# Making the low half of a weight block one step earlier in layers 2 and 4

**Profiler page.** How to read it: one execution, slowest core, us unless ns; L and a number is a source line. 1 busy time by engine, 2 the same in 40 slices (tenths; PEclk the granted TensorE clock), 3 DMA queues, 4 the chain that set the end, 5 groups by cost and what they waited for, 6 DMA issues and landing times.

```text
span 2370.3 us, 36051 instructions
## 1 busy us (share of the span) xinstructions
PE 2299.2 (97%) x14146; PEld 1883.6 (79%) x14146; DVE 1363.8 (58%) x2477; ACT 1077.0 (45%) x2066; POOL 34.5 (1%) x40
## 2 busy tenths in 40 slices
PE   8999999999889999999999999999999999999999
PEld 6658878777857998877667788888888887798888
DVE  5454433333646767577886334634434789756776
ACT  4443422222545555545556423522323765655543
POOL 0300000000100000000000000000000000000000
PEclk9999999999999999999999999999999999999999
DMA  8573333333365555355554332233232222254654
GB/s 296 180 275 109 98 116 125 116 121 110 107 221 189 189 181 173 98 187 189 203 208 165 104 102 80 84 96 99 96 98 98 90 90 72 60 170 145 192 183 150
DMA packets 95319, 335.57 MB, mean 142 GB/s; under 512 B 10672, under 2 KB 12848, under 8 KB 95024
## 3 DMA queue, kind: packets, MB, share of 16 engines
q1 hardware_dynamic: 95152, 333.28, 42.1%
HBM read 332.19 MB, written 1.05 MB: 141 GB/s over the span
## 4 chain that ended last, share of the span: by engine, by line
PE 80%; DVE 9%; ACT 5%; DMA 3%; issue 2%; SPq 0%; ACTq 0%; DVEq 0%
PE out L1433 19%; PE out L1434 18%; PE out L1435 18%; PE out L1427 7%; PE out L1431 3%; DVE w_lo L1835 2%; DMA raw<-stream 2%; PE sc L1499 2%; DVE stage L2180 2%; PE out L1371 1%; PE pt L1508 1%; ACT w_hi L1565 1%; PE pv L1524 1%; ACT e_t L1728 1%; PE aux L1331 1%
## 5 line engine op out<-in xcount | busy, mean ns | idle before, releaser
L1433 PE MATMUL out<-act,w_lo 128*128 128x512 f32 (+1 forms) x1816 | 647.4, 357 | 8.6 <-DVE w_lo L1835 3.1
L1565 ACT CAST w_hi<-raw 128x1024 fp32r<-128x1024 f32 (+2 forms) x444 | 453.1, 1023 | 409.6 <-PE out L1435 336.8
L1434 PE MATMUL out<-act,w_hi 128*128 128x512 f32 (+1 forms) x1816 | 637.0, 351 | 0.0
L1435 PE MATMUL out<-act,w_hi 128*128 128x512 f32 (+1 forms) x1816 | 637.0, 351 | 0.0
L1835 DVE TENSOR_TENSOR w_lo<-raw,w_hi 128x1024 fp32r<-128x1024 f32 (+2 forms) x444 | 528.2, 1193 | 125.1 <-ACT w_hi L1565 124.7
L1433 PEld LDWEIGHTS out<-act,w_lo 128*128 128x128 f32 x1816 | 345.6, 190 | 64.3 <-issue 13.3
L1435 PEld LDWEIGHTS out<-act,w_hi 128*128 128x128 f32 x1816 | 345.0, 190 | 45.5
L1434 PEld LDWEIGHTS out<-act,w_hi 128*128 128x128 f32 x1816 | 345.5, 190 | 42.8
L1433 PE MATMUL out<-mix,w_lo 128*128 128x512 f32 (+1 forms) x734 | 261.2, 356 | 1.0 <-DVE mix L2144 1.0
L1434 PE MATMUL out<-mix,w_hi 128*128 128x512 f32 (+1 forms) x734 | 260.1, 354 | 0.0
L1435 PE MATMUL out<-mix,w_hi 128*128 128x512 f32 (+1 forms) x734 | 260.1, 354 | 0.0
(11 more groups left out here) (275 smaller groups left out, 2873.6 us busy)
## 6 DMA issues: line engine op xcount, KB each, us to landing
raw<-stream SPq DMA_DIRECT2D x604, 512.0 KB, 3.6
raw<-stream SPq DMA_DIRECT2D x16, 384.0 KB, 3.3
raw<-stream SPq DMA_DIRECT2D x16, 256.0 KB, 2.7
x<-xin SPq DMA_DIRECT2D x4, 512.0 KB, 5.6
consts<-const SPq DMA_DIRECT2D x1, 1088.0 KB, 7.5
x<-ctx SPq DMA_DIRECT2D x1, 1024.0 KB, 5.7
out<-x SPq DMA_DIRECT2D x8, 128.0 KB, 1.7
vecs<-vec SPq DMA_DIRECT2D x1, 287.0 KB, 9.3
```

Source lines behind the costliest of these rows:

```text
L1433: nc.tensor.matmul(ps, wl, xh, start=(k == 0), stop=False)
L1434: nc.tensor.matmul(ps, wh, xl, start=False, stop=False)
L1435: ins = nc.tensor.matmul(ps, wh, xh, start=False, stop=(k == s.nk - 1))
L1565: nc.scalar.copy(w_hi[:, number % HL, 0:n], raw[:, place[number] % RAW, 0:n]).then_inc(S["hi_ready"], 1)
```

**Starting point.**

| | before |
|---|---|
| median of 3 runs | 2372.48 us |
| the profiled execution | 2372.1 us, span 2370.3 us |
| granted TensorE clock, mean | 0.991 |
| PE busy | 2299.2 us (97%) |
| DVE busy | 1363.8 us (58%) |
| ACT busy | 1077.0 us (45%) |
| chain that ended last, by engine | PE 80%, DVE 9%, ACT 5%, DMA 3%, issue 2% |
| low halves, line 1835 | 444, 528.2 us, 1193 ns each; DVE idle just before them 125.1 us, 124.7 of it until the cast, line 1565 |

**Task.**

```
px = modulate(rmsnorm(x, g), shift, scale) @ w_in      # conv_x | q_x | k_x | v_x | g_x
attn  = diff_attention(rope(q), keys, vals)             # 8 heads, two softmax maps each
conv  = silu(layernorm(depthwise_conv31(a * sigmoid(g))))
y     = (sig(g_conv) * (conv @ w_conv_out) + sig(g_attn) * (attn @ w_attn_out)) @ w_out
x     = x + gate1 * y;   x = x + gate2 * (relu(h @ w1)**2 @ w2)
```

**Patch.** The condition in `split_due` becomes false, so that nothing is put into `due`: at the step of block s, DVE subtracts block s + 3 in every layer and for every role.

```
@@ -1844,7 +1844,7 @@
                     split_lo(due.pop())
                 if s is None:
                     return
-                if s.layer in (1, 3) and s.role in ("q", "v", "pool", "glu", "sig", "yconv", "yattn"):
+                if False:
                     due.append(s.number + AHEAD)
                 else:
                     split_lo(s.number + AHEAD)
```

**Effect.** New time over old: 1.0074, so slower.

The changed kernel took 2391.0 us (median of 6 runs, 2386.58 to 2392.19), the kernel before 2372.48 us. The ratio is 1.0074, with a 95% interval from 1.0061 to 1.0087, by which the change costs some 17.5 us (the two medians are 18.5 us apart). The profiled execution took 2390.9 us with a span of 2389.1 us, 18.8 us longer than before.

The account below looks back on a forecast made before the run. It took DVE's queue, more than PE, to set the pace in layer 4. Terms 5.2 + 9.3 + 1.8 + 2.2 + 1.6 + 0.3 + 3.4 = 23.8 us on 2372.1 gave 2396 us, range 2382 to 2408.

Parts of the forecast that it names:

- A plain head, 1.3 us, 5.2 for four: Layer 4's heads 4 to 7: DVE's stops for casts make the key's product 1.3 us late in each, 5.2 us together.
- The 0.8 and 0.5 us of the sum: Plain head: 0.8 us left of the query step's stop, plus 0.5 us waiting for the cast at the v block's place.
- The first three heads, 9.3 us: Layer 4's first three heads: stops behind a table load, plus value blocks in the first two, 3.4 + 3.4 + 2.5 us.
- 0.9 us more: Value block's step, first two heads of layer 4: its low half waits for a later cast, delaying the convolution's product 0.9 us.
- The start, 1.8 us: Start of layer 4: a cast and a subtraction now precede the clearing, so the key's norm is 1.8 us later.
- The last head and behind it, 2.2 + 1.6 us: Layer 4: 2.2 us from waits in the last head; 1.6 us behind it from one more low half and product.
- Layer 2, 0.3 us: Layer 2: the low half before a conditioning weight's load ends 0.3 us later, between a 3.3 gain and a 1.3 loss.
- The clock, two falls for 3.4 us: Layer 4's heads: PE's longer waits bring two falls of the granted clock to 0.50, costing 3.4 us.
- Hidden stops: Rival: DVE's idle time takes up all of its stops, about 2373 us; chance 0.05.
- fewer places: Rival: seven heads cost 1.3 us each, the last head's waits and the clock nothing, 11.2 us, 2383 us; chance 0.20.
- a clock that falls often: Rival: the clock falls in every head and twice in the last, 15.3 in place of 3.4 us, 2408 us; chance 0.15.
- The earlier loads: Rival: staging slots free sooner, loads start earlier, and layer 2's stall of 3.3 us goes, 2369 or 2367 us; chance 0.03.

Follow-up runs that it names:

- e6: The changed kernel, with ACT casting for the next weight step ahead of the exponentials in layers 2 and 4: 2371.18 us, ratio 0.9998 to the kernel before.
- e11: The changed kernel, with the cast ahead of the exponentials at the value steps of layers 2 and 4 alone: 2388.22 us, ratio 1.0075 to the kernel before.
- e5: The kernel before, with DVE subtracting three ahead at once only at the steps of layer 4's v blocks: 2375.46 us, ratio 1.0023.
- e8: The changed kernel, with 12 unread filler matmuls on PE ahead of the spreads of layer 4's first three heads: 2388.28 us, ratio 1.0072 to the kernel before.
- e4: The kernel before, with DVE subtracting three ahead at once only at the steps of layer 4's query blocks: 2373.38 us, ratio 1.001.
- e2: The kernel before, with DVE subtracting three ahead at once only in layer 4's heads: 2384.57 us, ratio 1.0058.
- e3: The kernel before, subtracting three ahead at once only at layer 4's gates and products of w_conv_out and w_attn_out: 2374.79 us, ratio 1.0017.
- e1: The kernel before, with low halves made three ahead at once in layer 2 alone: 2369.78 us, ratio 0.9993.
- e9: The kernel before, with layer 2 alone subtracting three ahead at once and casting ahead of the exponentials: 2366.8 us, ratio 0.9981.

**Why the prediction was right or wrong.**

The forecast was 2396 us with its own range from 2388 to 2403, and the time is 2391.0 us: the direction, the places and the main mechanism were right, and the size was too large, 23.8 us against 17.5. Of the 5.0 us between the sum and the 18.8 us of the trace half is chance: the terms measure 21.3 us together, and the rest of the program happened to be 2.5 us shorter.

*What moves and why it costs.* Right, and shown by e6: with the same order on DVE and the casts in time, the heads lose nothing. PE never waited for a low half there, so the earlier ones served nobody. The Trainium skill (Perfetto Trace Analysis, Per-instruction lifecycle) states that ACT and DVE are strict FIFO; the trace agrees, with taps and normalizing standing still behind the subtraction that waits 2.72 us at 2025.88.

*A plain head, 1.3 us, 5.2 for four.* The mechanism held, with DVE's idle time at L2023 gone, the size was a little off: 1.12, 1.12, 1.12 and 0.45 us, 3.8 together. The 0.8 and 0.5 us of the sum appear as 0.69 and 0.43 (e11), and as PE's waits of 0.67 us at the spread and 0.42 us at L1532. The step that failed is that all of DVE's lateness behind the key's product goes to the scores, "So 1.3 us": DVE has no gap there, as said, but PE meets the lateness at these two places ahead of the scores, and had about 0.2 us of slack at them, which e5 shows as well (0.98 of 1.22 us). The seventh head I had taken like the others without its own rows: at its own spread PE does not wait, and what is left is the wait at 2042.39, just behind the spread before.

*The first three heads, 9.3 us.* Measured 2.5, 2.9 (4.5 less the 1.6 us of clock) and 3.3, together 8.7 us. The table counts from spread to spread, so what a head's v block and value block cost falls into the next column: the value blocks of the first two heads are in columns 2 and 3, and the third is not the cheapest. "0.9 us more" for the value block's step held. Its product before and then in e8, column 2:

```profile
1907.95 0.42 DVE L1961 TENSOR_TENSOR stage<-e_t,out 128x256 f32<-128x256 f32 x1 [2.06 <-PE out L1435]
```
```profile
1911.84 0.41 DVE L1981 TENSOR_TENSOR stage<-e_t,out 128x256 f32<-128x256 f32 x1
```

The product stands 8.47 us behind the spread at 1899.48, and 9.36 behind that at 1902.48. So 4.0 + 0.9 less DVE's idle 1.9 is 3.0 us, and PE's wait at the spread rose by 2.8 and 2.9 us in columns 2 and 3. Two other steps failed. "The same 0.5 us at the v block's place" is missing in the first head: DVE stops 0.18 us there (1902.46), and PE does not wait behind it; in the second it stops 0.48 us, and PE waits 0.41 (1937.54). And the first head is not "taken alike": column 1 has 1.2 us of DVE's idle time to give (e4) and not 1.9, and PE's wait at its spread is 2.5 us.

*The start, 1.8 us.* Measured 1.80, and again 1.8 in the profiles of e2 and e6. In e4, where the low half concerned stays one step later, it is nothing.

*The last head and behind it, 2.2 + 1.6 us.* Measured 1.5 + 3.1 us in the trace, 4.0 by the runs of e3 (1.7 to 6.2). In the trace 6.8 us at 0.50 stand where 3.4 stood, worth up to 1.7 us. The spread at which the two columns part lies between the terms of the sum, so PE's waits compare better with them. For the variance PE waits 3.55 us where it waited 2.60 (1.0 forecast), at the first product of `w_conv_out` 3.10 where it waited 2.00 (1.2 forecast), and a wait of 1.45 us is new (1.6 forecast), one product ahead of that of the earlier trace rows, which stays at 0.50 us:

```profile
2120.13 0.39 PE L1433 MATMUL out<-conv_hi,w_lo 128*128 128x256 f32 x1 [1.45 <-DVE stage L1984]
```

In e3 the three grow by 0.95, 0.74 and 1.43 us. Whether the second and third come from waiting for casts or from the place of the subtractions was not tried; they stay in e6. The stretch of gates and attention products costs nothing, as forecast: from the cast at 2110.56 us before to that at 2143.70 the shift stays at 18.48 us. Behind it PE's wait for L2222 rose from 0.31 to 0.79 us, for which I had no term.

*Layer 2, 0.3 us.* +0.8 in the one trace, which the kernels with an unchanged layer 2 show as well, and -1.6 (-3.8 to +0.2) in the runs of e1. Both lie inside the bounds of -3.3 to +1.3, but neither confirms the term, and the sign that I named, more than 1 us shorter, is neither met nor excluded.

*The clock, two falls for 3.4 us.* Two came in the heads as forecast, but only one of them cost time, 1.6 us (e8). A price of 1.7 for each was the error: behind 1902.34 DVE came to wait for what PE made slowly, behind 1966.19 PE would have waited for DVE anyway. That there were two is luck as well: e11 has four in these heads, and e2's first lies in head 1.

*What does not belong to the change.* I had expected the rest of the program to keep its length within 1 us. It was 2.5 us shorter in this execution.

*The rivals.* Hidden stops, fewer places and a clock that falls often are out by the distances. The earlier loads were judged rightly as they stood, but their mechanism is real: the reason that I gave against them, that the cast follows the same exponentials, is the one thing that e9 changes, and then order and casts together are worth 4.5 us in layer 2, with the clock's part in it.

Of the signs named ahead, the 57 us of DVE's wait, the idle time at L2023 and the clock in the first heads came. PE's wait for L2034 came in seven of eight places, up to 3.1 us in place of 2.5, and not in the seventh head.

**What to carry to other kernels.**

Moving work earlier on an in-order engine is only free if its input is already there at the new place: read the end of the producer's instruction on its own engine against the time at which the consumer arrives, and count all that stands behind it. What a stop costs is its length less the idle time further on before the next thing that PE waits for, and a subtraction that leaves that stretch counts as idle time gained (e4). The same idle time pays for one stop only: 1.45 us took up a value step's lateness in e6 and not in the changed kernel, where the query step's stop had used it. If consumer and producer are both to come earlier, move the producer first: the cast in ACT's idle time ahead of the exponentials made the changed order free, and in layer 2 better than before.

**What was not expected of the hardware.**

A stretch of 3.4 us at granted clock 0.50 cost 1.6 us in one head, where a cast that DVE waits for stood behind PE's work, and nothing two heads later, where PE went on to wait for DVE. Such stretches come and go between executions: in its profile the kernel before had one from 1845.6 to 1852.4 us, and e1, whose instructions are the same there, had none. A single trace prices such a stretch badly; the distance between two marks with and without it (32.17 and 30.57 us) does it well.
